# A two-stack block of float32 on one core: the opening reordered, its first projection made before the shift is added

## The chip, the core and the metric

One core of one Trainium2 chip runs one launch. All data is float32. The metric is the device time of a launch in microseconds.

## The reference, cut to what matters

Two blocks follow each other, each with two layers; the change lies in the first few per cent of the first one. With `c` and `c_ctx` the conditions of the latent sequence `x` (256 tokens of 1024) and of the context `ctx` (256 tokens of 1024):

```
silu_c, silu_cc = silu(c), silu(c_ctx)
mod   = silu_c  @ ada_w[0] + ada_b[0]          # 6144 numbers: sh1, sc1, g1, sh2, sc2, g2
mod_c = silu_cc @ ada_w[0] + ada_b[0]
h  = rmsnorm(x,   norm_w[0,0]) * (1 + sc1)  + sh1
hc = rmsnorm(ctx, norm_w[0,0]) * (1 + csc1) + csh1
...
proj = h @ ab_w_in                             # 1024 x 4128, for h and for hc
rq, rk, rv, rg, mq, mk, mv, mo, mg = split(proj, 512 each, mg 32)
# rq, rk: rope; mq, mk: a convolution over 3 tokens and silu; mg: 32 gates, their scans set the mLSTM's weights
```

`(n * s + sh) @ W` is `(n * s) @ W + sh @ W`: a shift that is the same for all tokens may be multiplied by W apart.

## The kernel before

`hT` holds h and hc turned (8 blocks k of 128 features, 512 tokens: x in columns 0 to 255, ctx behind it). Weights come in panels of 8 x 512 columns (2 MB, two DMAs) from SP's queue into a ring of four slots. The order of the panels is written out by hand and is the same in SP's program and in that of the engines; SP loads panel m once panel m-4 is released, and a panel is released by the first matmul of the next one (`panel`; with `beside=True` it is held one longer). `ada_w[0]` has 12 panels of 512 columns: 0 and 1 the shift sh1, 2 and 3 the scale sc1, 4 to 11 what later parts need. `ab_w_in` has eight panels and one of 32 columns, the gates.

An ada panel is multiplied in one of two ways. PE's `ada` makes 32 matmuls of 128 columns with the two conditions as stationary operand, DVE copies the result (`ada_copied`), PE turns it (`ada_turned`), DVE adds the bias (`ada_biased`). Or DVE accumulates the panel weighted by the conditions (`ada_acc`: 2 TENSOR_SCALAR and 14 SCALAR_TENSOR_TENSOR of 128x512), PE sums over partitions with 8 small matmuls (`ada_sum`, which waits for `acc_ready`), and DVE takes the result (`ada_end`, three small instructions). Panels 0 to 3 go the first way, 4 to 11 the second, one beside each projection panel.

A matmul of float32 stands in the trace as two instructions of PE.

PE's program: turn x and ctx; `ada` of panels 0 and 1; `norm_sum` (sums of squares, from ACT's squares that DVE has added up); `ada` of panels 2 and 3; `norm_spread`; then the projections. DVE scales (`norm`: 16 SCALAR_TENSOR_TENSOR, each a `scaled`) and ACT adds the shift (16 ACTIVATE, each an `h_ready`); every first matmul on a block k waits for `h_ready`. First come the gates (32 rows), then `for n, kind in enumerate("fftfffft")`, eight panels of four blocks: "f" with features in the rows, "t" with tokens. Results take turns in four banks; block i waits until block i-4 is evicted (`proj_taken`). In panel n=2 the rotations of rope lie between its token blocks: each needs DVE's result of the one before.

Behind the gates' eviction into `graw` ACT's queue splits them into `gate` with four DMAs (`gates_split`). DVE waits for them ahead of `mrow` and panel n=2's accumulation. ACT makes decay strips for eight heads (exponentials), POOL multiplies and adds them.

Of the kernel before, what the change touches and what calls it, by code (L numbers as in the profile page):

```python
# [12 lines left out]
P = 128  # L13
D = 1024
KD = D // P
L = 256
# [89 lines left out]
def build(nc, A, out, stop=99):  # L106
    ctx = ExitStack()
    with ctx:
# [101 lines left out]
        for name in (  # L210
# [16 lines left out]
            "tok_turned", "tok_copied", "sum_cleared",  # L227
# [244 lines left out]
        def _(sp):  # L472
# [44 lines left out]
            for i in range(4):  # L517
                ada_panel(A["ada_w"][0], i)
            if stop >= 1:
                plain(A["ab_w_in"][0], [(4096, 32)])  # L520
                for i, cc in enumerate((0, 512, 1024, 2048, 2560, 1536, 3584, 3072)):
                    plain(A["ab_w_in"][0], [(cc, 512)])
                    ada_panel(A["ada_w"][0], 4 + i)
# [14 lines left out]
                sp.wait_ge(s["acc_ready"], 8)  # L538
# [80 lines left out]
        def _(pe):  # L619
# [55 lines left out]
            def ada():  # L675

                w = panel(8, 512)
                bank = ada_bank()
                for k in range(8):
                    for a in range(4):  # L680
                        last = mm(bank[32 * a:32 * a + 2, 0:P], conds[:, 0:2, k], w[:, k, a * P:(a + 1) * P],
                                  k == 0, k == 7)
                last.then_inc(s["ada_ready"], 1)

# [6 lines left out]
            def ada_sum(nconds, acc=acc_t):  # L691
# [3 lines left out]
                fresh[0], held[0] = held[0], 1  # L695
# [244 lines left out]
            for i in range(2):  # L940
                ada()
                ada_turned(i, c["ada"].n)
            norm_sum(T2)
            for i in (2, 3):
                ada()
            for i in (2, 3):
                ada_turned(i, c["ada"].n - 1)
            if stop >= 1:
                norm_spread(T2)
                await_h(2)  # L950
                w = panel(8, 32)
                project(w, slice(0, 32), T2, rows=(0, 32))
                for n, kind in enumerate("fftfffft"):
                    w = panel(8, 512)
# [13 lines left out]
                    if n == 3:  # L968
# [4 lines left out]
                        last.then_inc(s["pe_for_dve"], 1)  # L973
                    ada_sum(2)
# [552 lines left out]
            if stop >= 8:  # L1527
# [9 lines left out]
                for n in range(4):  # L1537
# [3 lines left out]
                    last.then_inc(s["tok_turned"], 1)  # L1541
# [204 lines left out]
        def _(dve):  # L1746
# [97 lines left out]
            def last_adas():  # L1844

                for i in (2, 3):
                    ada_copied(i)
                for i in (2, 3):
                    ada_biased(i)
# [254 lines left out]
            c["panels"].n = 4  # L2104
            ada_copied(0)
            ada_biased(0)
# [1388 lines left out]
```

## Time and profile before

| | us |
|---|---|
| median of 3 runs | 2358.73 (2355.25 to 2359.42) |
| the profiled execution's own time | 2356.24 |
| its span in the trace | 2354.5 |
| PE busy | 2256.8 (96%) |
| DVE, ACT, POOL busy | 1064.7, 429.0, 109.4 |
| mean granted clock of PE | 0.981 |

PE is TensorE, DVE VectorE, ACT ScalarE, POOL GpSimd, SP SyncE. PE is busy nearly throughout; only the first 43 us, where weights and conditions come in, are mostly idle on it. The chain that ended last, followed back from the last instruction, is PE for 89% of the span.

### The profile page before, as it was taken

What the parts mean: (1) busy time and instruction counts of PE and PEld (TensorE: products, weight loads), DVE (VectorE), ACT (ScalarE), POOL (GpSimd) and SP (SyncE); (2) the same over time, 40 slices, a digit from 0 to 9 for tenths busy, and PEclk for the clock granted to TensorE, in tenths of its full rate; (3) what the DMA queues carried; (4) which work ended last, traced back from release to release, by engine and by line L of the source; (5) the groups of instructions that cost most, each with busy time, mean ns of one, the idle gap of its engine ahead of it and who ended that gap; (6) DMA issues with size and microseconds to landing.
All of it is one profiled execution on the core that took longest, in us unless ns stands there. A gap on an engine that the chain in (4) does not pass through costs nothing.

```text
span 2354.5 us, 38626 instructions
## 1 busy us (share of the span) xinstructions
PE 2256.8 (96%) x16614; PEld 1642.3 (70%) x16614; DVE 1064.7 (45%) x2031; ACT 429.0 (18%) x1007; POOL 109.4 (5%) x103
## 2 busy tenths in 40 slices
PE   6999999999999999899999989999998989999997
PEld 3444453488885887588888568888775877777775
DVE  4586455488885346834432654441344530000001
ACT  3211251100000022710001031000332321111101
POOL 0210210000002210000000000000002000000000
PEclk9999999999999999999999999999999989999999
DMA  9334422155454232048884316886534249889995
GB/s 357 137 125 159 158 68 87 57 170 188 143 179 123 74 129 95 2 166 295 288 220 136 130 41 208 288 274 173 188 108 144 73 141 329 310 315 333 331 345 184
DMA packets 306119, 427.97 MB, mean 182 GB/s; under 512 B 11603, under 2 KB 166770, under 8 KB 305706
## 3 DMA queue, kind: packets, MB, share of 16 engines
q1 hardware_dynamic: 303412, 422.55, 52.6%
q10 hardware_dynamic: 2550, 3.11, 0.4%
q8 instruction: 124, 2.03, 0.3%
q14 instruction: 33, 0.27, 0.0%
HBM read 424.41 MB, written 1.13 MB: 181 GB/s over the span
## 4 chain that ended last, share of the span: by engine, by line
PE 89%; DVE 6%; ACT 2%; issue 1%; DMA 1%; SPq 1%; DVEq 0%; ACTq 0%
PE banks L627 75%; PE banks L881 3%; DVE mem L1773 1%; ACT mem L2794 1%; DVE mem L1770 1%; PE banks L636 1%; PE banks L1568 1%; PE banks L990 1%; DVE mem L1766 1%; DMA mem<-in_ada_w 1%; PE banks L1025 1%; DVE mem L2348 1%; PE banks L1399 1%; PE banks L1632 1%; PE banks L845 1%
## 5 line engine op out<-in xcount | busy, mean ns | idle before, releaser
L627 PE MATMUL banks<-mem 128*32 128x128 f32 (+7 forms) x12532 | 1831.2, 358 | 27.4 <-ACT mem L2794 12.3
L627 PEld LDWEIGHTS banks<-mem 128*128 128x128 f32 (+5 forms) x12532 | 1323.4, 149 | 512.3 <-issue 295.5
L1770 DVE SCALAR_TENSOR_TENSOR mem<-mem 128x512 f32<-128x512 f32 (+6 forms) x509 | 366.5, 745 | 14.1 <-ACT mem L2794 4.5
L2794 ACT ACTIVATE mem<-banks 128x512 f32<-128x512 f32 (+7 forms) x351 | 139.8, 423 | 1091.0 <-PE banks L627 791.1
L2794 ACT ACTIVATE mem<-mem 128x256 f32<-128x256 f32 (+9 forms) x421 | 184.0, 490 | 664.7 <-DVE mem L1770 519.0
L1773 DVE TENSOR_TENSOR mem<-mem,banks 128x256 f32<-128x256 f32 (+3 forms) x88 | 43.1, 491 | 567.3 <-ACT mem L2794 542.7
L1770 DVE SCALAR_TENSOR_TENSOR mem<-banks,mem 128x256 f32<-128x256 f32 (+7 forms) x258 | 133.6, 543 | 341.3 <-PE banks L627 225.8
L1773 DVE TENSOR_TENSOR mem<-mem 128x256 f32<-128x256 f32 (+14 forms) x282 | 162.1, 585 | 36.0 <-ACT mem L2794 21.2
L1773 DVE TENSOR_TENSOR mem<-banks,mem 128x256 f32<-128x256 f32 (+4 forms) x227 | 94.2, 419 | 115.2 <-PE banks L627 61.5
L636 PE MATMUL banks<-mem 128*128 128x128 f32 (+3 forms) x396 | 62.6, 296 | 29.0 <-DMA mem<-in_ctx 11.0
L636 PEld LDWEIGHTS banks<-mem 128*128 128x128 f32 (+3 forms) x396 | 47.2, 152 | 55.9 <-issue 21.5
L2794 ACT ACTIVATE mem<-banks,mem 128x512 f32<-128x512 f32 (+4 forms) x110 | 55.4, 512 | 140.9 <-DVE mem L1766 66.0
L881 PE MATMUL banks<-mem 128*128 128x256 f32 x320 | 75.6, 379 | 0.0
L881 PEld LDWEIGHTS banks<-mem 128*128 128x128 f32 x320 | 60.8, 190 | 8.3
L2794 ACT ACT_TABLE_LOAD x41 | 52.6, 1283 | 25.2 <-issue 24.5
L3386 POOL MEMSET mem<- 128x2048 f32 x1 | 1.8, 1805 | 928.7 <-DVE mem L1770 928.7
L1770 DVE SCALAR_TENSOR_TENSOR mem<-mem,banks 128x256 f32<-128x256 f32 x88 | 35.3, 476 | 7.0 <-PE banks L725 7.0
L3376 POOL TENSOR_TENSOR mem<-mem 128x1408 f32<-128x1408 f32 x3 | 9.5, 3157 | 462.6 <-DMA mem<-in_ffn_w_out 418.6
L2306 DVE RECIPROCAL mem<-mem 128x512 f32<-128x512 f32 x6 | 20.1, 3353 | 22.6 <-ACT mem L2794 22.5
L3364 POOL TENSOR_TENSOR mem<-mem 128x256 f32<-128x256 f32 x32 | 22.6, 730 | 158.8 <-DMA mem<-mix_rows 158.8
L990 PE MATMUL banks<-mem 64*128 64x256 f32 x192 | 27.0, 401 | 1.8 <-DVE mem L1770 1.6
L1568 PE MATMUL banks<-mem 128*128 128x192 f32 x128 | 26.1, 355 | 2.4 <-DVE mem L2718 2.4
(185 smaller groups left out, 830.3 us busy)
## 6 DMA issues: line engine op xcount, KB each, us to landing
mem<-in_ada_w SPq DMA_DIRECT2D x96, 1024.0 KB, 9.8
mem<-in_moe_w_gate_up SPq DMA_DIRECT2D x64, 1024.0 KB, 10.8
mem<-in_ffn_w_in SPq DMA_DIRECT2D x44, 1024.0 KB, 6.8
mem<-in_moe_w_down SPq DMA_DIRECT2D x48, 768.0 KB, 7.4
mem<-in_moe_w_gate_up SPq DMA_DIRECT2D x32, 768.0 KB, 12.5
mem<-in_ffn_w_out SPq DMA_DIRECT2D x32, 704.0 KB, 6.8
mem<-in_ffn_w_gate_up SPq DMA_DIRECT2D x22, 1024.0 KB, 6.4
mem<-in_ab_w_in SPq DMA_DIRECT2D x16, 1024.0 KB, 7.7
```

What stands on the lines that cost most here:

```text
L627: ins = nc.tensor.matmul(o, lhsT, rhs, start=start, stop=stop)
L636: return nc.tensor.transpose(o, i, ident[0:n, 0:n])
L845: last = nc.tensor.matmul(bank, lhs[:, k, :], rhs[:, k, :], start=False, stop=k == KE_FF - 1, skip_group_check=True)
L881: last = nc.tensor.matmul(bank, a[:, k, :], b[:, k, :], start=False, stop=k == 3, skip_group_check=True)
L990: last = nc.tensor.matmul(PS[2 * (n % 2) + j][:, i * L:(i + 1) * L], qk[r, first + 4 + p, key * P:(key + 1) * P], qk[r, first + p, q:q + L ...
L1025: nc.tensor.matmul(bank[j * HD:(j + 1) * HD, off + os.start:off + os.stop], mv[:, key, h * HD:(h + 1) * HD], mix_weights(h, u, d)[:, ws], ...
L1399: return nc.tensor.matmul(bank[into, (m % 8) * width:(m % 8 + 1) * width], lhsT, rhs, start=True, stop=True)
L1568: last = nc.tensor.matmul(bank[:, b * 2 * CAP:(b + 1) * 2 * CAP], h_tok[:, t, k * P:(k + 1) * P], pick[:, t, :], start=t == 0, stop=t == 1)
L1632: nc.tensor.matmul(moe_sum(4 * m + i), y_own[r, m, i % 2 * P:(i % 2 + 1) * P], back[r, e % 2, 0, :], start=False, stop=False, skip_group_c ...
L1770: return V.scalar_tensor_tensor(out=o, in0=a, scalar=sc, in1=b, op0=op0, op1=op1)
L1773: return V.tensor_tensor(o, a, b, op)
L2794: ac = lambda o, i, f, **k: nc.scalar.activation(o, i, f, **k)
```

## The change

SP loads ada panels 2 and 3 (the scale) first, then the first projection panel, then ada 0, ada 1, the second projection panel, the gates' panel, ada 4, and so on; two ada panels (8 and 9) come behind w_in's column 1536. The first projection panel is multiplied by h without shift, as soon as a block is scaled. Between its blocks 1 and 2 ada 0 is summed (now by DVE's accumulation) and ada 1 multiplied; between blocks 2 and 3 the shift itself is multiplied by the panel (`two_rows(w, mod)`), and the result is added in DVE's evictions of the four blocks. While block 3 is multiplied, ACT adds the shift to h in place, each k once block 3 has passed it (`h_passed`). The gates move behind the second projection panel (n=1), the split of the gates with them, on ACT's queue into the strip of head 5. The DMAs of `phase_a` and of six small vectors on ACT's queue move behind the first projected block. Nine accumulations of DVE stand where eight did.

```diff
-            for i in range(4):
+            for i in (2, 3):
                 ada_panel(A["ada_w"][0], i)
...
+                plain(w_in, [(0, 512)])
+                some_adas(2)
+                plain(w_in, [(512, 512), (4096, 32)])
+                some_adas(1)
+                for cc in (1024, 2048, 2560, 1536, 3584, 3072):
+                    plain(w_in, [(cc, 512)])
+                    some_adas(2 if cc == 1536 else 1)
...
-            for i in range(2):
-                ada()
-                ada_turned(i, c["ada"].n)
+            ada()
+            ada_turned(2, c["ada"].n)
             norm_sum(T2)
-            for i in (2, 3):
-                ada()
-            for i in (2, 3):
-                ada_turned(i, c["ada"].n - 1)
+            ada()
+            ada_turned(3, c["ada"].n)
             if stop >= 1:
                 norm_spread(T2)
+                w = panel(8, 512)
+
+                def unshifted(b, after=lambda k: None):
+
+                    bank = proj_item()
+                    for k in range(8):
+                        pe.wait_ge(s["scaled"], 2 * k + 2)
+                        last = mm(bank[:, :], w[:, k, b * P:(b + 1) * P], hT[:, k, :], k == 0, k == 7)
+                        if b == 3 and k < 7:
+                            last.then_inc(s["h_passed"], 1)
+                        after(k)
+                    return last
+
+                unshifted(0).then_inc(s["proj_ready"], 1)
+                unshifted(1).then_inc(s["proj_ready"], 1)
+                ada_sum(2, beside=True)
+                ada(beside=True)
+                copied = c["ada"].n
+                unshifted(2, lambda k: ada_turned(1, copied) if k == 1 else None).then_inc(s["proj_ready"], 1)
+                pe.wait_ge(s["ada_taken"], c["ada"].n)
+                two_rows(w, lambda k: mod[:, 0, k, :])
+                multiplied = c["ada"].n
+                unshifted(3, lambda k: ada_turned(0, multiplied) if k == 1 else None).then_inc(s["proj_ready"], 1)
                 await_h(2)
-                w = panel(8, 32)
-                project(w, slice(0, 32), T2, rows=(0, 32))
...
+                        if n == 5 and b == 1:
+                            ada_sum(2, beside=True)
...
+                    if n == 1:
+                        w = panel(8, 32)
+                        project(w, slice(0, 32), T2, rows=(0, 32))
                     ada_sum(2)
...
+                more[0] = 4
+                for b in range(4):
+                    bank = item()
+                    for j in range(2):
+                        last = V.tensor_scalar(qk[:, b, j * L:(j + 1) * L], bank[:, j * L:(j + 1) * L], shifted[:, b, j:j + 1], None, ALU.add)
+                    last.then_inc(s["proj_taken"], 1)
+                c["panels"].n = 6
+                ada_next()
+                for b in range(4, 8):
                     bank = item()
                     V.tensor_copy(qk[:, b, :], bank[:, :]).then_inc(s["proj_taken"], 1)
-                    if b % 4 == 3:
-                        ada_end()
+                bank = item()
+                V.tensor_scalar(graw, bank[0:32, :], rowvec[0:32, 32:33], None, ALU.add).then_inc(s["proj_taken"], 1)
+                ada_end()
 
                 dve.wait_ge(s["gates_split"], 64)
...
+                    if h == 5:
+                        act.wait_ge(s["proj_taken"], 9)
+                        for k in range(4):
+                            act.dma_start(gate[:, k, :], graw[8 * k:8 * k + 8, :]).then_inc(s["gates_split"], 16)
```

Three places show what moves. PE in the opening, before: `norm_sum`, ada 2 and 3 (2x128), their turns, `norm_spread`, the gates (32x512).

```order
L710 MATMUL banks<-mem 128x4 [waits norm_added]
L716 MATMUL banks<-mem 128x1 x4
L716 MATMUL banks<-mem 128x1 [waits norm_squared]
L716 MATMUL banks<-mem 128x1 x3
L627 MATMUL banks<-mem 2x128 [waits ada_taken,panel_loaded2]
L627 MATMUL banks<-mem 2x128 x31
L627 MATMUL banks<-mem 2x128 [waits ada_taken,panel_loaded3]
L627 MATMUL banks<-mem 2x128 x31
L636 MATMUL banks<-mem 128x128 [waits ada_taken] x2
L725 MATMUL banks<-mem 128x128 [waits norm_inverted]
L725 MATMUL banks<-mem 128x128 x3
L627 MATMUL banks<-mem 32x512 [waits h_ready,panel_loaded0]
```

And with the change, from `norm_spread` on (line numbers of the changed kernel, whose matmul helper is L637):

```order
L741 MATMUL banks<-mem 128x128 [waits norm_inverted]
L741 MATMUL banks<-mem 128x128 x3
L637 MATMUL banks<-mem 128x512 [waits scaled,panel_loaded2]
L637 MATMUL banks<-mem 128x512 [waits scaled] x15
L637 MATMUL banks<-mem 32x128 [waits ada_taken,acc_ready]
L637 MATMUL banks<-mem 32x128 x7
L637 MATMUL banks<-mem 2x128 [waits ada_taken,panel_loaded0]
L637 MATMUL banks<-mem 2x128 x31
L637 MATMUL banks<-mem 128x512 [waits scaled] x2
L646 MATMUL banks<-mem 128x128 [waits ada_taken]
L637 MATMUL banks<-mem 128x512 [waits scaled] x6
L637 MATMUL banks<-mem 2x128 [waits ada_taken]
```

Two blocks of 128x512 now stand between `norm_spread` and a wait for `acc_ready`, with ada 0's sum, ada 1's matmuls, a third block and the shift's product behind it.

DVE around the third panel (n=2), before: the last evictions of n=1, `ada_end`, `mrow` (8x1024) and the accumulation.

```order
L2143 COPY mem<-banks 128x512 [waits proj_ready] x4
L1773 TENSOR_TENSOR mem<-banks,mem 128x256 [waits ada_ready]
L1825 TENSOR_REDUCE mem<-mem 128x8 [waits dve_step]
L1773 TENSOR_TENSOR mem<-mem 128x8 [waits dve_step]
L1770 SCALAR_TENSOR_TENSOR mem<-mem 8x1024 [waits gates_split]
L1807 TENSOR_SCALAR mem<-mem 128x512 [waits panel_loaded2,dve_for_act]
L1807 TENSOR_SCALAR mem<-mem 128x512
```

With the change:

```order
L2193 COPY mem<-banks 128x512 [waits proj_ready] x4
L2195 TENSOR_SCALAR mem<-banks,mem 32x512 [waits proj_ready]
L1814 TENSOR_TENSOR mem<-banks,mem 128x256 [waits ada_ready]
L1866 TENSOR_REDUCE mem<-mem 128x8 [waits dve_step]
L1814 TENSOR_TENSOR mem<-mem 128x8 [waits dve_step]
L1811 SCALAR_TENSOR_TENSOR mem<-mem 8x1024 [waits gates_split]
L1848 TENSOR_SCALAR mem<-mem 128x512 [waits panel_loaded1,dve_for_act]
```

The gates' eviction (32x512), formerly the first of all evictions, now stands four instructions ahead of the wait for their split.

ACT, before: the 16 shifts, the split of the gates, the strips.

```order
L2794 ACTIVATE mem<-mem 128x256 [waits scaled] x16
L2910 DMA mem<-mem 8x512 [waits proj_taken]
L2910 DMA mem<-mem 8x512 x3
L2794 ACT_TABLE_LOAD [waits dve_for_act]
L2794 ACTIVATE mem<-mem 128x384 [waits phase_loaded]
L2794 ACTIVATE mem<-mem 128x384 x7
```

With the change (`h_passed` 7 is the last but one of the shifts' waits; the split stands between strips 4 and 5):

```order
L2849 ACTIVATE mem<-mem 128x256 [waits h_passed]
L2849 ACTIVATE mem<-mem 128x256
L2849 ACTIVATE mem<-mem 128x256 [waits proj_ready]
L2849 ACTIVATE mem<-mem 128x256
L2849 ACT_TABLE_LOAD [waits dve_for_act]
```

```order
L2849 ACTIVATE mem<-mem 128x384 [waits strip_made]
L2849 ACTIVATE mem<-mem 128x384 x3
L2981 DMA mem<-mem 8x512 [waits proj_taken,strip_made]
L2981 DMA mem<-mem 8x512 x3
L2849 ACTIVATE mem<-mem 128x384 x4
L2849 ACTIVATE mem<-mem 8x1024 [waits dve_for_act,strip_made]
```

The four split DMAs now wait for the ninth eviction, behind the strips of five heads, and the strip of the sixth head comes after them.

## Rows read from the trace of the kernel before

**Rows 1.** The page: the chain that ended last, by engine.

```profile
PE 89%; DVE 6%; ACT 2%; issue 1%; DMA 1%; SPq 1%; DVEq 0%; ACTq 0%
```

**Rows 2.** Stretches of the span: busy time of each engine, PEclk, DMA share, GB/s.

```profile
0.00:42.94 42.94, 20.11 (x322) 16.92 (x323) 14.13 (x36) 8.65 (x18) 0.20 (x4) 0.92 1.01 353
42.94:300.00 257.06, 255.62 (x810) 114.71 (x812) 163.04 (x258) 55.20 (x100) 39.19 (x45) 1.00 0.45 156
```

**Rows 3.** Timeline of PE, 23 to 60 us: start, us, instructions, idle before.

```profile
23.67 1.93 PE L627 MATMUL banks<-mem 128*2 128x128 f32 x64 [2.03 <-DMA mem<-in_ada_w]
...
27.42 0.38 PE L710 MATMUL banks<-mem 64*128 64x4 f32 x2
27.73 2.00 PE L716 MATMUL banks<-mem 128*128 128x1 f32 x16
32.40 3.60 PE L627 MATMUL banks<-mem 128*2 128x128 f32 x64 [2.67 <-DMA mem<-in_ada_w]
38.07 1.93 PE L627 MATMUL banks<-mem 128*2 128x128 f32 x64 [2.08 <-DMA mem<-in_ada_w]
...
42.94 17.52 PE L627 MATMUL banks<-mem 128*32 128x512 f32 x40 [1.24 <-ACT mem L2794]
```

**Rows 4.** A stretch in which PE did nothing: PEclk is its third column from right.

```profile
29.80:32.40 2.60, 0.00 (x0) 0.00 (x1) 0.00 (x0) 0.23 (x1) 0.00 (x0) 0.50 1.11 348
```

**Rows 5.** Timeline of ACT and DVE, 21 to 49 us.

```profile
21.33 4.27 ACT L2794 ACTIVATE mem<-mem 128x512 f32<-128x512 f32 x8 [2.52 <-issue]
...
21.68 0.17 DVE L1773 TENSOR_TENSOR mem<-banks,mem 128x8 f32<-128x8 f32 x1 [0.42 <-PE banks L636]
22.51 4.32 DVE L1773 TENSOR_TENSOR mem<-mem 128x512 f32<-128x512 f32 x6 [0.67 <-ACT mem L2794]
...
35.65 0.17 DVE L2112 TENSOR_SCALAR mem<-mem 128x16 f32<-128x16 f32 x1 [7.96 <-DMA mem<-in_moe_w_router]
...
41.38 6.36 DVE L1770 SCALAR_TENSOR_TENSOR mem<-mem,banks 128x256 f32<-128x256 f32 x16 [0.16 <-PE banks L725]
41.89 6.49 ACT L2794 ACTIVATE mem<-mem 128x256 f32<-128x256 f32 x16 [11.86 <-DVE mem L1770]
```

**Rows 6.** PE over one panel of projections, and over one ada sum.

```profile
49.90:77.35 27.45, 27.45 (x65) 1.00 0.34 120
77.35:78.14 0.79, 0.79 (x18) 1.00 0.00 0
```

**Rows 7.** Timeline of DVE and ACT's queue: gates' eviction, their split, the accumulation.

```profile
50.01 0.74 DVE L2126 TENSOR_SCALAR mem<-banks,mem 32x512 f32<-32x512 f32 x1 [2.28 <-PE banks L627]
...
50.78 2.77 ACTq L2910 DMA_DIRECT2D mem<-mem  x4
...
107.51 1.21 DVE L1770 SCALAR_TENSOR_TENSOR mem<-mem 8x1024 f32<-8x1024 f32 x1
...
119.70 0.68 DVE L2160 COPY mem<-banks 128x512 f32<-128x512 f32 x1
```

**Rows 8.** Where PE starts the third token block of its third panel.

```profile
123.06 7.13 PE L627 MATMUL banks<-mem 128*128 128x512 f32 x16 [0.68 <-DVE mem L1773]
```

**Rows 9.** Groups of instructions, 57 to 75 us: DVE and POOL, both busy.

```profile
L1770 DVE SCALAR_TENSOR_TENSOR mem<-mem 128x512 f32<-128x512 f32 x7 | 8.1, 1193 | 0.1
...
L3358 POOL TENSOR_TENSOR mem<-mem 128x384 f32<-128x384 f32 x6 | 6.9, 1148 | 0.0
```

**Rows 10.** Timeline of SP's queue: a store of 8 rows and what waits for it.

```profile
1764.54 0.30 SPq L572 DMA_DIRECT2D decay_rows<-mem  x1
1766.01 1.29 SPq L575 DMA_DIRECT2D mem<-decay_rows  x3
```

**Rows 11.** DMA issues, 77 to 95 us: KB each, us from issue to landing.

```profile
mem<-in_ada_w SPq DMA_DIRECT2D x2, 1024.0 KB, 10.8
```

**Rows 12.** Timeline around the sixth panel: DVE's accumulation, ACT's second eviction.

```profile
200.09 10.11 DVE L1770 SCALAR_TENSOR_TENSOR mem<-mem 128x512 f32<-128x512 f32 x14
...
210.40 0.60 ACT L2794 ACTIVATE mem<-banks 128x512 f32<-128x512 f32 x1 [6.19 <-PE banks L627]
```

More of the change, by code:

```diff
@@ L673, in ada_bank, with two_rows @@
                 return PS[4 + c["ada"].place(2)]
-            def ada():
-                w = panel(8, 512)
+            def two_rows(w, of):
                 bank = ada_bank()
@@ L680, in ada @@
                     for a in range(4):
-                        last = mm(bank[32 * a:32 * a + 2, 0:P], conds[:, 0:2, k], w[:, k, a * P:(a + 1) * P],
+                        last = mm(bank[32 * a:32 * a + 2, 0:P], of(k), w[:, k, a * P:(a + 1) * P],
                                   k == 0, k == 7)
                 last.then_inc(s["ada_ready"], 1)
+            def ada(beside=False):
+                two_rows(panel(8, 512, beside), lambda k: conds[:, 0:2, k])
             def ada_turned(i, copied):
@@ L2124, in _ @@
                 norm(0, 0, col("norm_w", 0, 8), 2, between=last_adas)
-                bank = item()
-                V.tensor_scalar(graw, bank[0:32, :], rowvec[0:32, 32:33], None, ALU.add).then_inc(s["proj_taken"], 1)
-                c["panels"].n += 1
-                more = [4]
+                more = [0]
                 def ada_next():
@@ L2194, in _ @@
                         ada_end()
[L2195 to L2198 removed]
+                ada_next()
+                ada_end()
+                ada_acc(0, 2)
+                ada_end()
+                c["proj"].n += 4
+                ada_next()
+                ada_end()
+                c["proj"].n += 4
                 ada_next()
@@ L2906, in _ @@
-            if stop >= 1:
-                norm(0, 0, 2)
-                act.wait_ge(s["proj_taken"], 1)
-                for k in range(4):
-                    act.dma_start(gate[:, k, :], graw[8 * k:8 * k + 8, :]).then_inc(s["gates_split"], 16)
+            if stop >= 1:
+                squares(T2, hT)
+                norm_root(4)
+                act.wait_ge(s["proj_ready"], 1)
+                act.dma_start(at(phase0, NPHASE_A), A["phase_a"]).then_inc(s["phase_loaded"], 16)
+                with nc.allow_non_contiguous_dma(reason="a few small vectors"):
+                    act.dma_start(lgam[:, 0, :], A["ret_log_gamma"].rearrange("a d h -> a (d h)").to_broadcast([P, 16])).then_inc(s["rows_loaded"], 16)
+                    act.dma_start(rowvec[:, 16:32], A["attn_sink"].to_broadcast([P, 16])).then_inc(s["rows_loaded"], 16)
+                    act.dma_start(rowvec[0:32, 32:33], A["mlstm_gate_b"].rearrange("a k h -> (k h) a")).then_inc(s["rows_loaded"], 16)
+                    act.dma_start(rowvec[0:8, 33:34], A["gdn_a_log_2"].rearrange("a h -> h a")).then_inc(s["rows_loaded"], 16)
+                    act.dma_start(rowvec[0:8, 34:35], A["gdn_dt_bias_2"].rearrange("a h -> h a")).then_inc(s["rows_loaded"], 16)
+                    act.dma_start(rw, A["moe_w_router_2"][0].rearrange("(k p) n -> p k n", p=P)).then_inc(s["rows_loaded"], 16)
+                for k in range(8):
+                    if k < 7:
+                        act.wait_ge(s["h_passed"], k + 1)
+                    else:
+                        act.wait_ge(s["proj_ready"], 4)
+                    for j in range(2):
+                        c["scaled"].next()
+                        v = hT[:, k, j * L:(j + 1) * L]
+                        ac(v, v, ACT.Identity, bias=mod[:, 0, k, j:j + 1]).then_inc(s["h_ready"], 1)
```

72 lines of the change are left out of this document (34 added, 38 removed).

## The prediction

> **What bounds the kernel now.** I read the page first: PE makes 89% of the chain that ended last, [rows 1]. The windows by stage then say where PE is not busy: before 42.94 us it works 20.1 us, from there to 300 us 255.6 of 257.1 [rows 2]. So after 43 us whatever ends later on PE ends the kernel later, and the opening is the one place where something can be had. There the timeline of PE shows ada panels 1, 2 and 3 waited for as DMAs: matmuls at 23.67, 32.40 and 38.07 us, and the first projection matmul at 42.94 [rows 3]. The reader is to see two more things. The sums of squares (27.42 to 29.73) are not held by a DMA, and the clock of PE stood at its lower level, 1.2 of 2.4 GHz, in the idle stretch behind them [rows 4]; the ada matmuls of 32.40 took 3.60 us where others took 1.93 [rows 3].
>
> **The opening, step by step.** The six small DMAs and `phase_a` no longer stand ahead of ACT's squares, which began at 21.33 after 2.52 us held by issuing [rows 5]. They can start at 18.8. DVE's six additions take 4.32 us and are now held by DVE's own ada bias, which ends at 21.85 [rows 5]: added up at 26.2 instead of 26.8. `norm_sum` takes 2.3 us (27.42 to 29.73) [rows 3], to 28.6. The second scale panel has been there since 23.67 [rows 3]; its matmuls follow. PE has by then done nothing for 4.6 us but the sums, so I price them at 3.60 us rather than 1.93: to 32.3. From the end of such matmuls (38.07 + 1.93) to the first scaling (41.38) it was 1.4 us [rows 3, 5]: scaling starts at 33.7, 7.7 us earlier. It takes 6.4 us [rows 5], to 40.1. The first projection panel comes one spacing of panels (38.07 - 32.40 = 5.7) after 23.67, at 29.4, ada 0 at 35: neither is waited for.
>
> PE makes blocks 0 and 1. A panel of four takes 27.45 us, so a block 6.86 [rows 6]; DVE's pace of 0.8 us per k is just faster. From 34.5 PE is done at 48.3. Now it waits: DVE accumulates ada 0 only after the scaling, and one accumulation takes 11.0 us (107.51 + 1.21 to 119.70) [rows 7], so `acc_ready` comes at 51.1. PE idles 2.8 us. Then ada 0's sum 0.8 [rows 6], ada 1 1.9, block 2 6.9, the shift's product 1.9 (the same 64 instructions as an ada), block 3 6.9, two turns 0.6: 19.0 us, to 70.1. ada 1 is loaded from 28.7 on and the second w_in panel from about 35, both landed by 50 at the 5.7 spacing. ACT's shifts take 6.49 us for 16 [rows 5], 0.81 per k, and follow block 3's 0.86 per k: hidden. The evictions with the shift run while the next block is made. `rows_loaded` stands ahead of DVE's copy for the last turn: issued once block 0 is done, at 41.4 and not at 18.8, it comes 22.6 us later than the 35.65 of before [rows 5], at 58; it is needed at 62.9, two matmuls into block 3. No cost, by 4 us of cover.
>
> So panel n=1 starts at 70.1 where it started at 78.14 [rows 6]. That is 8.0 us ahead, but the gates are still to do.
>
> **The third panel, where I think the gain is spent.** n=1 takes 27.5, the gates 6.9, ada 4's sum 0.8: n=2 starts at 105.3, against 106.4 (78.14 + 27.5 + 0.8) [rows 6]: 1.1 ahead. ada 4 is loaded from 70.1 on and lands within 10.8 [rows 11] at 81. Its accumulation, beside POOL's strips, has each of the 14 instructions at 0.72 [rows 12] to 1.19 us [rows 9]: 11 to 17.6, so bank 0 is free between 92.6 and 99.2; the gates want it at 97.6. I take 96 and no wait.
>
> Queued behind the gates is DVE. Evicted at 105.1 (0.74) [rows 7], the gates are split by ACT's four DMAs, 2.77 us in all, the last issued 2.1 us in [rows 7]. A store of eight rows was waited for 1.5 us [rows 10]: `gates_split` at 108.8. In the kernel before it had long come and DVE went straight on. Then `mrow` 1.2, accumulation 11.0 [rows 7], to 121.0. ACT makes head 5's strip just behind the split, and POOL's three instructions fall into this accumulation: two or three of DVE's at 1.19 for 0.72, I take 1.0 us (bounds 0 and 1.5). DVE is free at 122.0, and from there to the third token block it was 119.70 to 123.06 [rows 7, 8], 3.3 us: 125.3. PE alone would have been there at 120.8 (105.3, two blocks of 6.86, and four rotations that I estimate at 0.43 each, since a matmul of 512 columns is two times 0.43 and these have 256). The block starts 2.2 us later than before.
>
> PE is nearly idle from 119.9 to 125.3, twice as long as the 2.60 us of [rows 4]. I take one restart at the lower clock, 3.60 - 1.93 = 1.7 us [rows 3].
>
> The Trainium skill ("TensorE: Matmul & The Clock Gate", Part 1) says the same of the default: the throttled state is the rule and activity releases it. By it both idle stretches, at 48.3 and 119.9, could end at the lower clock; the trace agrees as far as it goes: one fall with 2.60 us of idleness [rows 4], and a stretch of 2.03 us with 1.93 for the matmuls behind it [rows 3]. With a fall at 48.3 too the sum would be 6.4 and not 4.7.
>
> **Behind it.** PE is full from there on [rows 2], and DVE stands to it as before. One ada sum more is left than before (seven, not six): 0.8 [rows 6]. The second accumulation of n=5 is covered: the first ends at 210.2, PE's second block shortly before the eviction at 210.40 [rows 12]; uncovered by 0 to 0.3.
>
> **Sum:** 2.2 + 1.7 + 0.8 = 4.7 us slower than the profiled execution. Its own time is 2356.24, 2.5 below the median of 2358.73. The sum gives 2360.9 by the one and 2363.4 by the other; I forecast the middle, 2362.2.
>
> Bounds: the clock stays up at both places and POOL costs nothing, 4.7 - 1.7 - 1.7 - 1.0 = 0.3 us. Upward: the sums of squares at half clock too (+2.3), the idle stretch at 48.3 (+1.7), the gates' bank (+1.6), n=5 (+0.3), POOL (+0.5): 11.1 us.
>
> **The port.** The Trainium skill ("SBUF — State Buffer", on the shared port pair) calls it an exclusive lock: a DVE instruction with two SBUF inputs and a POOL one that reads SBUF block each other whole. The trace agrees in kind, 1193 against 722 ns [rows 9, 12]. By the rule alone the two wide ones of POOL's three instructions, 1.15 us each [rows 9], would hold DVE for 2.3 where I take 1.0, and the sum would be 6.0.
>
> **Rivals.** Measurement here tells about 0.2% (4.7 us) from no change.
> - *Forecast* (0.50): one or two restarts at low clock and the late split, +3 to +8 us, 2362.2. For it: every wait above is in program order, and DVE's 11 us are the same in all its rows. Some of it falls within 0.2%.
> - *The clock stays up* (0.27): front and third panel at 2.4 GHz, +0.3 to +1.3; about 2358.5. For it: PE kept its clock over stretches of 2 us. Against: 4.6 and 5.4 us are longer. No change to be measured.
> - *Not slower: the split is hidden* (0.08): if the split came by 106.4, DVE would be free at 117.4 and PE would set the third block at 120.8; -2.3 + 0.8 = -1.5, 2356. It decides once the split takes under 1.3 us from the eviction; issuing alone takes 2.77 [rows 7], so it speaks against itself.
> - *More waits* (0.15): ada 4's accumulation at 1.19 throughout holds the gates' bank, and the idle stretch at 48.3 lowers the clock too; +1.6 + 1.7 on the sum, 8 us, 2365.5. The point: that accumulation ends after 96.9.
>
> **How the numbers follow.** Slower by over 0.2%: 0.32 of the forecast's 0.50, and the last rival's 0.15: 0.47. Faster by over 0.2% would need the split hidden and the wait at 48.3 gone, 0.06. Within: 0.47. Range: from 2356 less half a microsecond to the last rival plus 2.5, 2355.5 to 2368; the forecast's own is 2359 to 2367.
>
> **What the profile after would show.** First scaling at 32 to 35 us (before 41.38); first projection matmul at once behind it; an idle stretch of PE of about 3 us before ada 0's sum; panel n=1 starting at 68 to 72; DVE waiting some 4 us for ACT's DMAs near 105; PE idle 3 to 5 us in the third panel, PEclk 0.5 after it; one more sum in the sixth panel. Wrong if DVE has its accumulation of ada 5 under way before 108, if w_in's first panel lands after 34, or if a stage behind 300 us gives the delay back.

## The result, and the profile after

| | before | after |
|---|---|---|
| median of 8 runs each, same chip | 2357.48 us (2353.64 to 2364.48) | 2366.34 us (2364.43 to 2371.57) |
| ratio, 95% interval | | 1.0038 [1.0025, 1.0052] |
| profiled execution: its time, span, mean granted clock | 2356.24, 2354.5, 0.981 | 2371.57, 2369.8, 0.976 |
| first score matmul (PE, start of the mixing stage) | 281.4 us | 292.7 us |

The change makes the kernel 8.9 us slower by the medians, where 4.7 us was the sum and 2362.2 the forecast. The profiled execution of after is the slowest of its eight, and its mean clock the lowest (0.976; the other seven have 0.978 or 0.979), so its end says too much. I read the difference at one place instead: the first score matmul, behind which both kernels run the same instructions. There it is 11.3 us.

The chain by engine, from the page of after, answers to [rows 1]: PE still makes 89%.

```profile
PE 89%; DVE 7%; ACT 2%; issue 1%; DMA 1%; ACTq 0%; DVEq 0%; SPq 0%
```

The stretches of [rows 2] in after (busy time of PE, PEld, DVE, ACT, POOL; then PEclk, DMA share, GB/s):

```profile
0.00:42.94 42.94, 23.91 (x207) 18.28 (x208) 18.73 (x44) 7.49 (x15) 0.94 (x5) 0.88 0.97 343
42.94:300.00 257.06, 247.30 (x865) 111.47 (x865) 166.45 (x264) 51.86 (x89) 35.33 (x40) 0.98 0.45 154
```

Before 42.94 us PE does 3.8 us more than it did, and from there to 300 us it does 8.3 us less: PE was full there and is not any more. Where, the timeline says. First PE and DVE in the opening (answers to [rows 3, 5]):

```profile
21.77 4.31 DVE L1814 TENSOR_TENSOR mem<-mem 128x512 f32<-128x512 f32 x6
26.13 0.59 PE L726 MATMUL banks<-mem 64*128 64x4 f32 x2 [4.49 <-DVE mem L1814]
26.65 3.57 PE L732 MATMUL banks<-mem 128*128 128x1 f32 x16
30.15 3.59 PE L637 MATMUL banks<-mem 128*2 128x128 f32 x64
...
35.67 6.48 DVE L1811 SCALAR_TENSOR_TENSOR mem<-mem,banks 128x256 f32<-128x256 f32 x16 [0.56 <-PE banks L741]
36.81 13.97 PE L637 MATMUL banks<-mem 128*128 128x512 f32 x32 [0.67 <-DVE mem L1811]
...
53.15 5.78 PE L637 MATMUL banks<-mem 128*32 128x128 f32 x84 [2.36 <-DVE mem L1811]
```

The opening does what it was to do: scaling begins at 35.67 instead of 41.38, the first projection matmul at 36.81 instead of 42.94, and no DMA is waited for. PE then waits 2.36 us for DVE's accumulation of ada 0. What is slower than foreseen is `norm_sum`, 16 one-column matmuls in 3.57 us where they took 2.00.

Then the third panel, DVE, the two queues, POOL and PE (answers to [rows 7, 8]):

```profile
107.71 0.74 DVE L2195 TENSOR_SCALAR mem<-banks,mem 32x512 f32<-32x512 f32 x1 [6.29 <-PE banks L637]
107.92 0.92 SPq L482 DMA_DIRECT2D mem<-in_ab_w_in  x2
108.54 2.78 ACTq L2981 DMA_DIRECT2D mem<-mem  x4
109.20 1.44 SPq L482 DMA_DIRECT2D mem<-in_ada_w  x2
113.75 1.00 POOL L3422 TENSOR_TENSOR mem<-mem 128x384 f32<-128x384 f32 x1 [20.88 <-ACT mem L2849]
116.97 1.21 DVE L1811 SCALAR_TENSOR_TENSOR mem<-mem 8x1024 f32<-8x1024 f32 x1 [7.54 <-DMA mem<-mem]
119.14 10.12 DVE L1811 SCALAR_TENSOR_TENSOR mem<-mem 128x512 f32<-128x512 f32 x14
129.17 0.68 DVE L2211 COPY mem<-banks 128x512 f32<-128x512 f32 x1
129.91 2.47 PE L1004 MATMUL banks<-mem 128*128 128x256 f32 x4 [7.00 <-DVE mem L2211]
132.53 8.21 PE L637 MATMUL banks<-mem 128*128 128x512 f32 x16 [0.16 <-DVE mem L1814]
```

This is the late split, as the prediction had it: DVE stands 7.54 us for ACT's four DMAs, the accumulation of ada 5 is behind them, and PE waits 7.00 us for the copy behind that. The third token block starts at 132.53, not at 123.06. The chain in order of time shows what the 7.54 us are (start, us, what):

```profile
110.00 0.65 ACTq L2981
...
110.68 6.27 DMA mem<-mem
116.97 1.22 DVE mem L1811
```

From the issue of the last one to its landing it is 6.27 us. Around ACT's issues in the timeline stand SP's two, of 2 MB each (four DMAs of 1024 KB). The clock, from stretches of after (columns as above):

```profile
26.10:30.20 4.10, 4.07 (x22) 4.04 (x26) 0.00 (x0) 0.00 (x0) 0.00 (x0) 0.50 1.05 386
53.15:58.76 5.61, 5.61 (x84) 3.59 (x85) 1.30 (x4) 0.00 (x0) 0.00 (x0) 0.73 0.00 0
108.54:116.97 8.43, 8.43 (x23) 4.18 (x22) 0.83 (x3) 2.31 (x4) 2.41 (x3) 1.00 1.00 313
129.90:132.50 2.60, 2.44 (x4) 1.00 (x4) 2.41 (x6) 0.00 (x0) 0.00 (x0) 0.50 0.00 0
132.50:135.00 2.50, 2.47 (x4) 1.18 (x4) 2.35 (x6) 0.00 (x0) 0.00 (x0) 0.55 0.00 0
```

PEclk is the granted clock, 1.00 for 2.4 GHz and 0.50 for 1.2. PE runs at the lower level in three places: over the sums and the scale panel behind them, for a part of the stretch behind the wait at 50.8, and at the start of the third block. In the stretch of the split's flight the DMA engines are full (share 1.00, 313 GB/s).

**The 11.3 us by place, against the prediction's terms.** Panel n=1 should have begun at 70.1; block 3 ended at 73.4, 3.3 later (sums and turning at half clock, and the fall at 53). The gates' eviction ends at 108.45, so again 3.3 later than 105.1. From there to the end of DVE's wait it is 8.5 us and not 3.7: 4.8 more. `mrow`, accumulation and the step to the copy take 12.2 and not 13.2: POOL was done with its strips before the accumulation began, 1.0 less. The third block is then 7.2 later than the 125.3 of the prediction. It takes 8.21 for 7.13, a restart of 1.1 where I had 1.7. So 4.7 + 7.2 - 0.6 = 11.3. In this sum the 0.8 of the extra ada sum stands as predicted, and the rows bear it out: from the end of the third block to the first score matmul it is 151.93 us in after (132.53 + 8.21 to 292.67) and 151.17 before (123.06 + 7.13 to 281.36).

### The profile page after: what moved, and what is told of

It is laid out like the page before. It is cut to its first block, busy times and chain, and to the rows that moved or that the text cites. A ratio compares the mean times of both kernels' runs of the same rounds, so it can differ in the third digit from the quotient of the medians.

```text
span 2369.8 us, 38686 instructions
## 1 busy us (share of the span) xinstructions
PE 2266.3 (96%) x16630; PEld 1648.1 (70%) x16630; DVE 1078.8 (46%) x2054; ACT 429.5 (18%) x1007; POOL 110.3 (5%) x103
## 4 chain that ended last, share of the span: by engine, by line
PE 89%; DVE 7%; ACT 2%; issue 1%; DMA 1%; ACTq 0%; DVEq 0%; SPq 0%
PE banks L637 75%; PE banks L897 3%; DVE mem L1811 2%; DVE mem L1814 1%; ACT mem L2849 1%; PE banks L646 1%; PE banks L1609 1%; PE banks L1031 1%; DVE mem L1807 1%; PE banks L1440 1%; PE banks L1066 1%; DVE mem L2403 1%; PE banks L1673 1%; PE banks L861 1%; PE banks L1073 0%
## 5 line engine op out<-in xcount | busy, mean ns | idle before, releaser
L637 PE MATMUL banks<-mem 128*128 128x256 f32 (+7 forms) x12548 | 1837.2, 359 | 22.0 <-ACT mem L2849 11.2
L637 PEld LDWEIGHTS banks<-mem 128*128 128x128 f32 (+5 forms) x12548 | 1326.3, 150 | 509.4 <-issue 296.6
L1811 DVE SCALAR_TENSOR_TENSOR mem<-mem 128x512 f32<-128x512 f32 (+4 forms) x523 | 376.9, 746 | 21.8 <-DMA mem<-mem 7.5
L646 PE MATMUL banks<-mem 128*128 128x128 f32 (+3 forms) x396 | 63.4, 299 | 28.0 <-DMA mem<-in_ctx 11.3
L1848 DVE TENSOR_SCALAR mem<-mem 128x512 f32<-128x512 f32 x46 | 21.5, 488 | 18.7 <-DMA mem<-in_ada_w 16.1
```

Of the source, the lines that this page charges most:

```text
L637: ins = nc.tensor.matmul(o, lhsT, rhs, start=start, stop=stop)
L646: return nc.tensor.transpose(o, i, ident[0:n, 0:n])
L1811: return V.scalar_tensor_tensor(out=o, in0=a, scalar=sc, in1=b, op0=op0, op1=op1)
```

## The experiments

Each kernel is after with one edit, or several. "Place" is the start of the first score matmul of its profiled execution: before 281.4, after 292.7. Times are medians. The median of before beside the first four was 2356.61, beside the next three 2358.44, beside the last two 2358.15; the ratio with its interval is made from runs side by side and need not be the quotient of two medians.

| kernel | 84 matmuls at 53 us | third block starts | it takes | place | us | ratio to before |
|---|---|---|---|---|---|---|
| after | 5.78 | 132.5 | 8.21 | 292.7 | 2366.34 | 1.0038 [1.0025, 1.0052] |
| split_behind | 4.30 | 125.4 | 8.13 | 285.5 | 2362.54 | 1.0019 [1.0008, 1.0030] |
| hold_weights | 4.30 | 127.9 | 8.61 | 288.4 | 2364.56 | 1.0026 [1.0014, 1.0038] |
| warm | 4.30 | 126.9 | 7.13 | 285.9 | 2365.71 | 1.0033 [1.0022, 1.0044] |
| pe_shift | no wait | 130.0 | 9.66 | 291.5 | 2366.32 | 1.0034 [1.0022, 1.0046] |
| gates_back | 5.94 | 126.7 | 7.13 | 285.8 | 2361.01 | 1.0012 [1.0003, 1.0020] |
| all_three | no wait | 120.2 | 7.13 | 279.2 | 2353.35 | 0.9980 [0.9971, 0.9989] |
| early_scale | no wait | 120.2 | 7.13 | 279.3 | 2354.08 | 0.9983 [0.9975, 0.9992] |
| small_first | 4.30 | 131.4 | 9.15 | 292.5 | 2367.27 | 1.0036 [1.0023, 1.0050] |
| two_moves | no wait | 123.0 | 7.13 | 282.0 | 2357.84 | 1.0001 [0.9992, 1.0010] |

Two columns are there to keep an edit apart from the clock. The 84 matmuls behind the wait at 50.8 (ada 0's sum, ada 1 and the start of block 2) take 4.30 us at the full clock; in split_behind, hold_weights and small_first the clock stayed up there, in after and gates_back it fell, behind the same wait of 2.36 us (2.37 in hold_weights). No edit of these kernels is at work there before that time except small_first's and, in gates_back, the order of two panels; so 1.5 us of the difference between such a place and that of after I take for chance of one execution. The third block takes 7.13 us at the full clock.

**split_behind: the wait for the split moved behind the accumulation.**

```diff
-                dve.wait_ge(s["gates_split"], 64)
                 fg, ig = gate[:, 1::2, :], gate[:, 0::2, :]
-                post(stt(mrow, fg, -1.0, fg, ALU.mult, ALU.max), "dve_for_act", "fa")
...
                 ada_next()
+                dve.wait_ge(s["gates_split"], 64)
+                post(stt(mrow, fg, -1.0, fg, ALU.mult, ALU.max), "dve_for_act", "fa")
```

> The changed kernel with one move on DVE: the accumulation of ada 5 stands ahead of the wait for the gates' split and of `mrow`, not behind them. Late-split theory (DVE's wait for four small DMAs, from 109.4 to 116.97 us in the profile after, is what holds the third panel): the accumulation starts at 109.5, ends at 120.6, `mrow` takes 1.2, the third token block starts at 125.2 and not at 132.5, PE's idle stretch ahead of it shrinks from 7.0 to about 3 us, its clock stays up and the block takes 7.1 and not 8.2 us: about 8 us faster than the changed kernel, so within 1 to 2 us of the kernel before. Low-clock theory (the loss is PE at 1.2 GHz, the wait is secondary): 1 to 2 us faster than the changed kernel, third block near 131.

DVE goes on at once, and the copy comes 7.2 us sooner (122.02 for 129.17); 1.7 of this was there already at the gates' eviction (106.02 for 107.71), so the edit is worth 5.5. From its timeline:

```profile
52.93 4.30 PE L637 MATMUL banks<-mem 128*32 128x128 f32 x84 [2.36 <-DVE mem L1811]
...
106.02 0.74 DVE L2195 TENSOR_SCALAR mem<-banks,mem 32x512 f32<-32x512 f32 x1 [6.29 <-PE banks L637]
...
108.22 0.88 DVE L1848 TENSOR_SCALAR mem<-mem 128x512 f32<-128x512 f32 x2 [0.48 <-DMA mem<-in_ada_w]
109.14 12.84 DVE L1811 SCALAR_TENSOR_TENSOR mem<-mem 128x512 f32<-128x512 f32 x15
122.02 0.69 DVE L2211 COPY mem<-banks 128x512 f32<-128x512 f32 x1
...
125.39 8.13 PE L637 MATMUL banks<-mem 128*128 128x512 f32 x16 [0.16 <-DVE mem L1814]
```

The place moves by 7.2 us, of which 5.5 are the edit's, and the ratio falls by half the loss (1.0038 to 1.0019; the two intervals still touch). By the ratios no other single wait costs as much. It is not all: the kernel is still slower than before.

**hold_weights: the weights do not fly beside the split.** SP waits for the split ahead of the panel that it issued at 107.92.

```diff
                 for cc in (1024, 2048, 2560, 1536, 3584, 3072):
+                    if cc == 2048:
+                        sp.wait_ge(s["gates_split"], 64)
                     plain(w_in, [(cc, 512)])
```

> The changed kernel; SP waits for the gates' split before it issues the panels of w_in's column 2048 and ada 6, which it otherwise issues at 107.9 and 109.2 us, beside ACT's four split DMAs of 108.5 to 111.3. Theory that the small DMAs stand behind 4 MB of weights on the same DMA engines: without these two panels the split is there 1.5 us after its last issue, at about 112.5 and not 116.97; DVE, the third token block and the rest come 4 to 5 us earlier. Rival (the path from ACT's queue to DVE is slow by itself, or another traffic holds it): the split is there at 116 to 117 all the same and nothing moves by more than 1 us. The held panels are wanted at 149 us, so holding them costs nothing in either.

The same piece of the chain:

```profile
108.22 0.63 ACTq L2983
...
108.88 1.98 DMA mem<-mem
110.88 1.22 DVE mem L1813
```

and the stretch from first issue to landing, 4.12 us where it was 8.43:

```profile
106.76:110.88 4.12, 4.12 (x11) 1.90 (x10) 0.83 (x4) 1.33 (x3) 0.00 (x0) 1.00 0.25 77
```

The four small DMAs are the same; with 77 GB/s beside them and not 313 the last one lands in 1.98 us, not 6.27. So 4.3 us of the landing is the company of the weights. Of this 1.4 us is given back: the accumulation now runs beside POOL's strips (its first 2 + 14 instructions take 12.4 us and not 11.0). It is the 1.0 of the prediction, which the late landing had hidden. The third block takes 0.4 longer (8.61 for 8.21), and 1.8 us were won ahead of the split, at the gates' eviction (105.93), most of it by the clock at 53 us: 1.8 + 4.3 - 1.4 - 0.4 is the 4.3 of the place, and the edit's own share is the middle two, 2.9. The Trainium skill ("DMA: Bandwidth & Descriptors", the anatomy of one DMA) gives a DMA issued from GpSimd a roughly constant cost of some 2.0 us. These four are issued from ACT, so it is not the same path; the 1.98 is near it, and the 6.27 shows that no such constant holds here beside the weights.

**warm: PE kept busy by matmuls whose result nobody reads** (they change no output), 5 ahead of `norm_sum`, 2 in the wait at 51, 7 behind the second block of the third panel.

```diff
+            def keep_warm(n):
+                for _ in range(n):
+                    nc.tensor.matmul(PS[7][:, :], const("ones"), mem[:, const0:const0 + 512], start=True, stop=True)
...
+            keep_warm(5)
             norm_sum(T2)
```

> The changed kernel with extra matmuls of PE whose results nobody reads, in an unused bank: 5 ahead of the sums of squares, 2 ahead of ada 0's sum, 7 ahead of the rotations of the second token block in the third panel (each 0.86 us, so 4.3, 1.7 and 6.0 us in idle stretches of 4.5, 2.4 and 7.0). Low-clock theory: the granted clock is 1.00 throughout; the sums of squares take 2.3 and not 4.1 us, ada 3's matmuls 1.9 and not 3.6, scaling starts at 32.2 and not 35.7, ada 0's sum and ada 1 take 2.7 and not about 4.5, the third token block 7.1 and not 8.2: 3.5 + 1.5 + 1.1, about 6 us faster than the changed kernel. Late-split theory alone: the idle waits in the third panel stay as long, so the gain is only what the front gives; if the front is not on the path, under 1.5 us.

PE in its timeline:

```profile
22.00 4.46 PE L647 MATMUL banks<-mem 128*128 128x512 f32 x10
...
26.97 1.95 PE L737 MATMUL banks<-mem 128*128 128x1 f32 x16
28.84 1.93 PE L637 MATMUL banks<-mem 128*2 128x128 f32 x64
...
49.50 4.30 PE L637 MATMUL banks<-mem 128*32 128x128 f32 x84 [0.65 <-DVE mem L1820]
...
126.86 7.13 PE L637 MATMUL banks<-mem 128*128 128x512 f32 x16 [0.68 <-DVE mem L1823]
```

The sums take 1.95 us instead of 3.57 and the second scale panel 1.93 instead of 3.59; the third block takes 7.13. The three falls of the clock are gone, and the place is 6.8 us sooner. Of the 6.8 us, 5.1 are there at the gates' eviction (102.59), and 1.5 of those, at 53 us, other kernels had by chance. But the ratio is 1.0033, where its place lets one expect about 1.0019. Part of the gap is that the place is that of one execution, 2363.30 us, the second fastest of ten whose median is 2365.71; for the rest I have no cause. So by the places low clock weighs as much as the split (6.8 against 5.5), and only the ratios (1.0033 against 1.0019) put the split first.

**pe_shift: ada 0 made by PE**, like ada 1, instead of accumulated by DVE and summed.

```diff
-                ada_sum(2, beside=True)
+                ada(beside=True)
                 ada(beside=True)
...
-                ada_next()
-                ada_end()
+                ada_copied(0)
                 ada_copied(1)
+                ada_biased(0)
```

> The changed kernel with ada 0 multiplied by PE, as before the change, not accumulated by DVE: PE goes from its second block straight to the matmuls of ada 0 and ada 1 (1.93 us each), without waiting for `acc_ready` at 53.1. Theory that DVE's 11 us stand in the way: no idle stretch at 50.8, no fall of the clock there, panel n=1 starts at about 71.0 and not 73.4, all else the same behind it: 2 to 3 us faster than the changed kernel. Rival (the third panel's wait hides it): the split lands at a time of its own and the third token block starts at 132 all the same; no change.

The wait of 2.36 us is gone, since nothing is left to wait for:

```profile
37.06 19.49 PE L637 MATMUL banks<-mem 128*128 128x512 f32 x164 [0.67 <-DVE mem L1818]
...
112.75 1.03 PE L1011 MATMUL banks<-mem 128*128 128x256 f32 x4
...
127.33 2.47 PE L1011 MATMUL banks<-mem 128*128 128x256 f32 x4 [6.69 <-DVE mem L2217]
129.96 9.66 PE L637 MATMUL banks<-mem 128*128 128x512 f32 x16 [0.16 <-DVE mem L1821]
```

PE is at the first rotations at 112.75 instead of 115.01, and the third block begins 17.2 us behind them where it was 17.5, so 2.6 us sooner. But it takes 9.66 us and not 8.21: PE is slow for longer, though it was idle for less (6.69 us and not 7.00). So a gain of 2.3 us gave 1.1 at the place and nothing that the medians can show. The split passed the gain on; the low clock behind it took 1.4 back.

**gates_back: the gates' product and its split ahead of the second projection panel again**, the rest of the change kept. (Before the change the gates stood ahead of the first panel; here they come behind it. SP's order, DVE's eviction and ACT's split move with them.)

```diff
                 await_h(2)
+                w = panel(8, 32)
+                project(w, slice(0, 32), T2, rows=(0, 32))
...
-                    if n == 1:
-                        w = panel(8, 32)
-                        project(w, slice(0, 32), T2, rows=(0, 32))
```

> The changed kernel with only the gates' move undone: their panel is loaded and multiplied right behind the first projection panel, evicted behind the first four blocks, and split by ACT at once, ahead of the strips. Late-split theory: the split is there 30 us before DVE asks, the third panel's accumulation starts about 2 us after the panel, and the third token block at about 125 and not 132.5, as in the kernel with the accumulation ahead of the wait (125.4): 5 to 7 us faster than the changed kernel, the first score matmul at 286 to 288 us (kernel before 281.4, changed one 292.7). A cost of this order itself: the second projection panel now goes into the slot that the first one frees, so PE may wait 1 to 2 us for it behind the gates. Rival (the loss is spread over the opening: one more sum, the clock, DVE's extra accumulation): at most 2 us faster.

```profile
81.76 35.37 PE L637 MATMUL banks<-mem 128*128 128x512 f32 x96 [2.12 <-DMA mem<-in_ab_w_in]
...
90.95 16.92 DVE L1810 SCALAR_TENSOR_TENSOR mem<-mem 128x512 f32<-128x512 f32 x14
...
126.73 7.13 PE L637 MATMUL banks<-mem 128*128 128x512 f32 x16 [0.68 <-DVE mem L1813]
```

`mrow` starts at 111.17 and waits for no DMA, and the third block is full speed, 5.8 us sooner. But it is not the 123.06 of before: it is 3.7 later, and 3.6 of that is there when panel n=1 starts, at 81.76 and not 78.14 [rows 6]. Of this 2.1 us is PE's wait for the second projection panel, the cost of this order that the expectation named; the other 1.5 lies ahead of it, in an opening with the low clock (5.94 us at 53). The accumulation of ada 4 falls beside POOL's strips, at 16.92 / 14 = 1.21 us an instruction, but holds nobody: PE needs 35.2 us from the start of n=1 to the first rotations here and before alike (81.76 to 116.97, 78.14 to 113.35). The move of the gates answers for most of the change: 1.0038 falls to 1.0012, though the low clock is still there.

**all_three: split_behind and pe_shift and five unread matmuls ahead of `norm_sum`**, with `mrow` behind the second pair of rotations.

```diff
+            keep_warm(5)
             norm_sum(T2)
...
                     rotate(4 + t)
+                    if t == 1:
+                        post(stt(mrow, fg, -1.0, fg, ALU.mult, ALU.max), "dve_for_act", "fa")
```

> The changed kernel with three remedies together: ada 0 multiplied by PE and not accumulated by DVE; the accumulation of ada 5 ahead of the wait for the gates' split, and `mrow` behind the second pair of rotations; 5 matmuls that nobody reads ahead of the sums of squares. If the three causes are separate and are all there is: scaling at 32.5 us, panel n=1 at 67.5, third token block at 118.5 (kernel before 123.06), first score matmul at 277.5 (281.4), so 3 to 4 us faster than the kernel before. If the opening has another limit behind them (a panel not yet loaded, POOL beside DVE), the third token block is at 121 or later and the time is that of the kernel before or above.

```profile
26.60 1.95 PE L737 MATMUL banks<-mem 128*128 128x1 f32 x16
28.47 3.10 PE L637 MATMUL banks<-mem 128*2 128x128 f32 x64
...
34.13 19.49 PE L637 MATMUL banks<-mem 128*128 128x512 f32 x164 [0.70 <-DVE mem L1824]
...
120.17 7.13 PE L637 MATMUL banks<-mem 128*128 128x512 f32 x16 [0.68 <-DVE mem L1827]
```

2353.35 us, 0.2% faster than before and 0.6% faster than after: the version that beats both. The clock fell this time behind the sums (3.10 us for the scale panel and not 1.93).

**early_scale: the second scale panel ahead of `norm_sum`** in all_three, with two unread matmuls and not five (DVE's copy of the panel moves ahead of the scaling with it).

```diff
-            norm_sum(T2)
+            keep_warm(2)
             ada()
-            ada_turned(3, c["ada"].n)
+            copied = c["ada"].n
+            norm_sum(T2)
+            ada_turned(3, copied)
```

> As the kernel with three remedies, but the matmuls of ada 3 (there since 23.67 us) fill the idle stretch ahead of the sums of squares, behind 2 matmuls that nobody reads, and are off the path from the sums to the scaling. Expected: scaling at 30 to 30.5 us and not 32.5, since the two scale panels no longer follow the sums; all behind it 2 us earlier, if the first projection panel has landed by 30.5: third token block at 116.5, first score matmul at 275.5, 5 to 6 us faster than the kernel before. If the weights bound it (first projection panel landed at 32 or later): no better than the kernel with three remedies.

```profile
31.57 22.22 PE L637 MATMUL banks<-mem 128*128 128x512 f32 x164 [0.67 <-DVE mem L1825]
```

A stretch of its first block (columns as above):

```profile
34.00:36.00 2.00, 2.00 (x4) 0.70 (x3) 2.00 (x6) 0.00 (x0) 0.00 (x0) 0.50 1.05 386
```

The first block starts 2.6 us sooner than in all_three, and the same 164 matmuls take 22.22 us and not 19.49: PEclk is still 0.50 up to 36 us. The gain was paid back to the clock to the last tenth (third block 120.20), and my expectation was missed by 3.8 us.

**small_first: the seven small DMAs again ahead of ACT's squares.**

```diff
-                squares(T2, hT)
-                norm_root(4)
-                act.wait_ge(s["proj_ready"], 1)
                 act.dma_start(at(phase0, NPHASE_A), A["phase_a"]).then_inc(s["phase_loaded"], 16)
...
+                squares(T2, hT)
+                norm_root(4)
```

> The changed kernel with one part undone: the DMAs of `phase_a` and of the six small vectors are issued ahead of ACT's squares again, as in the kernel before. What the part is worth by the trace: DVE's additions of squares start 0.7 us later, and the first projection panel lands 2.6 us later, at about 32, still ahead of the scaling at 35.7. Scaling starts 0 to 1 us later than in the changed kernel and the rest follows; the third panel keeps its late split. So the same time as the changed kernel, up to 1 us slower. Rival (the moved DMAs are themselves in somebody's way at 44 to 47 us, or `rows_loaded` is): 1 us or more faster.

```profile
27.09 0.58 PE L726 MATMUL banks<-mem 64*128 64x4 f32 x2 [5.25 <-DVE mem L1814]
...
54.01 4.30 PE L637 MATMUL banks<-mem 128*32 128x128 f32 x84 [2.36 <-DVE mem L1811]
...
131.40 9.15 PE L637 MATMUL banks<-mem 128*128 128x512 f32 x16 [0.16 <-DVE mem L1814]
```

The sums begin 1.0 us later. That the place is none the later (292.5) is chance: the clock did not fall at 53 us, 1.5 won, and stayed low for longer in the third block, 0.9 lost. The median, 2367.27, cannot be told from that of after. This part of the change is worth 1 us at most.

**two_moves: all_three without the unread matmuls.** The diffs are those above, less `keep_warm`.

> The kernel with three remedies without the matmuls that nobody reads: ada 0 multiplied by PE, the accumulation of ada 5 ahead of the wait for the split, `mrow` behind the second pair of rotations. Those matmuls moved the scaling from 35.7 to 33.1 us, so if nothing hides it the third token block starts 2.5 us later than 120.2, at 122.7, and the first score matmul at 281.7: the time of the kernel before (281.4) within 1 us. If something behind the front hides it (DVE's accumulation, POOL), it is as fast as the kernel with three remedies, 279.2.

```profile
122.95 7.13 PE L637 MATMUL banks<-mem 128*128 128x512 f32 x16 [0.68 <-DVE mem L1821]
```

The third block at 122.95 and the ratio 1.0001 say that with the two repairs the change stands where before stood, [rows 8]. The rest of what all_three has over before, 0.2% by the ratios, is the five unread matmuls: 2.8 us at the third block and at the place.

**The ledger.** Over these kernels the place less 281.4 is between 0.4 us less and 2.6 us more than the ratio less 1 times 2357 us, for after too (11.3 against 8.9); warm alone has 4.5 against 7.8. So the place is a fair measure to some 2.5 us. Of after's 11.3, 1.5 is the fall of the clock at 53 us (5.78 us for 4.30). Every place is read from one trace, and the intervals of after, split_behind, hold_weights, warm, pe_shift and small_first overlap. What stands clear of after's interval is gates_back, two_moves, all_three and early_scale: the kernels without the split's wait that also have a second repair or the old order of the gates.

## Why the prediction was right, and where it was short

The mechanism held: slower, by the split of the gates that DVE waits for in the third panel, with further shares of low clock and the ada sum. The size was short: 8.9 us by the medians for 4.7, just above the forecast's own 3 to 8, and 11.3 by the place, just above the upper bound of 11.1. That the time itself, 2366.34, lies within the forecast's 2359 to 2367 owes 1.2 us to the median of before beside it, 2357.48 and not 2358.73. Two terms that came out smaller (POOL 1.0, the restart 0.6) hide a part of what the others missed. Of the signs, the first scaling (35.67 for 32 to 35), panel n=1 (73.4 for 68 to 72), DVE's wait (7.54 for some 4) and PE's idle stretch (7.00 for 3 to 5) all lie on the slow side. By its own steps:

- **The opening.** Additions at 26.1 (26.2 predicted), no DMA waited for, the wait for `acc_ready` 2.36 us (2.8). Scaling at 35.67, not 33.7. The step that failed is "`norm_sum` takes 2.3 us": it took 4.1 at half clock, which I had only among the bounds.
- **Panel n=1 at 70.1:** 73.4. 2.0 from the scaling, the rest from the clock at 53 us, which was priced 0 in the sum and 1.7 in the bounds and measured 1.5.
- **The gates' bank,** priced as no wait: right. PE comes to the gates at 100.6; ada 4's accumulation had ended at 98.4. (The rival's sign, "that accumulation ends after 96.9", came true to the letter and means nothing, since PE was 3 us later too.)
- **"A store of eight rows was waited for 1.5 us: `gates_split` at 108.8"** is the mis-sized term, and the largest miss. It measured 6.27 us for 1.5. The row that I took it from, [rows 10], is a store with almost nothing beside it; hold_weights gives 1.98 with the weights held back. The order of work would have told me: as PE ends the gates a panel's slot comes free, SP issues the next w_in panel into it in the same microsecond, and an ada panel 1.3 us later.
- **POOL, 1.0:** 0 in after, since the accumulation came too late to meet it; 1.4 where it did (hold_weights), between the 1.0 taken and the 2.3 of the paragraph on the port.
- **Restart, 1.7:** 1.1 at the third block.
- **One more ada sum, 0.8:** right, by the 151.93 us against 151.17 between the third block and the place, which leaves nothing uncovered in n=5 either.

Rivals: the clock did not stay up. The split was not hidden; the two kernels in which DVE does not wait for it (split_behind, gates_back) gain 7.2 and 6.9 us at the place, 5.5 of the first by the edit itself. That rival's condition was set too wide: its 117.4 is 106.4 plus the accumulation and leaves out `mrow`'s 1.2. "More waits" was half right: the clock did fall behind the wait at 50.8, but the gates' bank held nobody, so that its 8 us came near is in part luck. Nothing behind 300 us gave back more than the 2.4 us by which place and medians differ.

On the clock the Trainium skill ("TensorE: Matmul & The Clock Gate", Part 1) has the throttled state as the default that activity releases. After 4.5 us of idleness or more the sums ran at half clock in every kernel without unread matmuls, as the rule has it; the 2.36 us at 50.8 ended both ways.

Open: why warm's ratio does not follow its place, and in how many of after's runs the clock fell at 53 us, since only one of them has a trace. So how the loss divides between the low clock and the wait for the split is known to some 3 us only.

## What to carry to other kernels

A small transfer that an engine waits for must be priced by what SP issues beside it, not by a quiet row, and on an engine that works in order the long independent work goes ahead of that wait and not behind it. A head start must be followed to a place where both orders have done the same work: the first projection matmul came 6 us sooner, but the gates, ada 0, ada 1 and the shift's product had only moved behind it, and with the late waits repaired (two_moves) the third block stands at 122.95 for 123.06. And an experiment read from one trace must first be cleared of what the clock did by chance ahead of the edit. Where PE stands idle before short work, look at PEclk over that work: a few matmuls that nobody reads bought 2.8 us.

## What the hardware showed that I had not expected

- The clock can fall with PE hardly idle: in all_three, behind 4.46 us of full matmuls and 1.95 us of one-column ones, the next 64 took 3.10 us for 1.93; in warm, with the same edit there, they took 1.93. Whether the one-column matmuls are the reason no run separates.
- The length of the idle stretch did not tell how long the clock stayed low behind it: the third block took 8.21 us behind 7.00 us of waiting (after), 9.66 behind 6.69 (pe_shift), 9.15 behind 6.48 (small_first) and 8.61 behind 4.13 (hold_weights), for 7.13 at full clock.
- PEclk stayed at 0.50 for 5 us of projection matmuls in early_scale, so work that comes early may be run slowly.
- DVE and POOL beside each other for a whole accumulation: 1.21 us an instruction over 14 (gates_back), against 0.72 alone; [rows 9] had 1.19. Here it cost PE nothing.
